# Dilated attention: the widest mask as rows of the maxima's product, two buffers for joined blocks, the last inverse by ScalarE

## The chip, the cores and the metric

The kernel runs on one core of a Trainium2 chip. The time is that of one launch on the device, in microseconds (us). All times inside the kernel are counted from the first instruction of the profiled execution. The engines work side by side and wait for each other by semaphores: TensorE (PE: matrix products; PEld: its weight loads), VectorE (DVE), ScalarE (ACT), GpSimd (POOL) and SyncE (SP), whose queue issues the loads. Matrix products land in eight banks of PSUM; the other tensors lie in SBUF.

## The reference

Two networks run one after the other. The first has two layers; a layer joins a latent attention and a dilated attention. Only the dilated attention is touched:

```python
DIL_PAIRS = ((128, 1), (512, 4), (2048, 16))
...
def banded_attention(q, k, v, half):
    ...
    valid = ((jnp.abs(qpos[:, :, None] - kpos[:, None, :]) <= half)
             & (kpos[:, None, :] >= 0) & (kpos[:, None, :] < L))
    s = jnp.einsum('nbqhd,nbkhd->nbhqk', qp, kw).astype(jnp.float32) * (Dh ** -0.5)
    s = jnp.where(valid[None, :, None], s, -jnp.inf)
    m = jnp.max(s, axis=-1, keepdims=True)
    e = jnp.exp(s - m)
    l = jnp.sum(e, axis=-1, keepdims=True)
    o = jnp.einsum('nbhqk,nbkhd->nbqhd', (e / l).astype(v.dtype), vw)
    lse = (m + jnp.log(l))[..., 0]
...
    alpha = jax.nn.softmax(jnp.stack(lses, axis=0), axis=0)
    out = jnp.einsum('gbsh,gbshd->bshd', alpha, jnp.stack(outs, axis=0).astype(jnp.float32))
```

There are 512 tokens, 8 heads of width 64 and three groups (dilation 1, 4 and 16), so the result is one softmax over the keys of all three groups: one maximum over the groups, one sum, one weighted mix of the values.

## The kernel before

Each layer has a stage `dilated_attention` between the projection (`project_in`) and the latent attention (`mla_attention`). A stage ends with a barrier of all engines. The order of instructions on each engine is that of the code; semaphores (`wait_ge`, `then_inc`) are the only links between engines.

A first part finds the maxima (TensorE L813 to L833, VectorE L943 and L947), and VectorE turns them into rows of bfloat16 parts, `negmax`, and the same rows with tokens ordered by class modulo 4, `negmax_c` (L954 to L959).

Then comes the loop that the change is about: rounds n = 0 to 16, round n working on pair n // 4 of heads and on block kind b = n % 4 (b = 0 and 1: the two key blocks of the narrow band; b = 2: dilation 4; b = 3: dilation 16, where a query sees every key of its own class modulo 16, so that in a block of one class modulo 4 the mask is p % 4 == f % 4). In a round TensorE does, in this order:

- `masked_scores(n)`: identity times mask, two products of 512 columns (L844), then eight products of keys and queries on top (L849). It waits for ScalarE's exponential of round n - 2.
- `shift_scores(n)`: selector `sel` times the rows of the maxima, two products (L861), so that the maximum is subtracted.
- in odd rounds from 3 on `weights((n - 3) // 2)`: eight products with ones (L907) that add up the exponentials of two rounds. They read `both`, the sum of the two blocks, which GpSimd makes (the "join", L805).
- `values(n - 1)`: eight products of values and exponentials (L896).

The last two rounds add up their exponentials without a join (L916).

ScalarE takes one exponential of 128x1024 per round (L990) into one of two halves of `pt`; from round 2 on it waits for the join that reads the half it overwrites. GpSimd's join number s reads the exponentials of rounds 2s and 2s + 1.

VectorE does two things in this loop. It folds chunks of the modulation weights (`ada.fold`, L683 and L686), ten half pairs dealt out as 3, 3, 2 and 2 over the pairs of heads; and for each pair, behind its folds, it takes the reciprocal of the sums (L973) and two products (L975, L977):

```python
                for pair in range(PAIRS):
                    for half in (range(0, 3), range(3, 6), range(6, 8), range(8, 10))[pair]:
                        ada.fold(dve, half)
                    ...
                    dve.wait_ge(used, 4 * pair + 4)
                    dve.wait_ge(totalled, 2 * pair + 2)
```

`totalled` counts the finished blocks of `weights`. `mixed` counts the second product of a pair; TensorE's `values` waits for it before it starts pair p in the bank of pair p - 2. After the loop TensorE adds up the folded modulations (L696, one part per pair of chunks, each behind its folds), and VectorE copies them out (L704) as its last instruction of the stage. SP loads ten chunks into a ring of four; from the fifth on a load waits for folds.

Of the kernel before, what the change touches and what calls it, by code (L numbers as in the profile page):

```python
# [17 lines left out]
BF16 = mybir.dt.bfloat16  # L18
# [7 lines left out]
P = 128  # L26
# [21 lines left out]
NEG = -1e30  # L48
DIL = (1, 4, 16)
# [685 lines left out]
def dilated_attention(nc, m, layer, a):  # L735
# [8 lines left out]
    with stage(nc, f"dil{layer}") as sem, ExitStack() as c:  # L744
# [4 lines left out]
        m.negmax_c = c.enter_context(nc.sbuf_tensor(f"dil_negmax_c{layer}", [96, T], BF16))  # L749
        zeroed, masked, picked = sem("zeroed"), sem("masked"), sem("picked")  # L750
        m.sel = c.enter_context(nc.sbuf_tensor(f"sel{layer}", [96, HEADS, P], BF16))
# [7 lines left out]
        mixed = sem("mixed")  # L759
# [14 lines left out]

        def near(h, i):
            return m.kd0[halves(h % 2), h // 2, i * P:i * P + 256]

        with nc.Block(no_gpsimd_drain=True) as block:
            @block.sync
            def _(sp):  # L780
# [3 lines left out]
                sp.dma_start(m.sel[:].bitcast(U16), a["sel"]).then_inc(picked, 16)  # L784
                sp.dma_start(first_uq(m), m.w_uq[bass.ds(layer, 1), 0].rearrange("l p n -> p (l n)"))\
# [5 lines left out]
            def _(pool):  # L791
                nc.gpsimd.memset(m.negmax[:], 0.0).then_inc(zeroed, 1)  # L792
                nc.gpsimd.memset(m.negmax_c[:], 0.0).then_inc(zeroed, 1)
# [7 lines left out]
                for step in range(2 * PAIRS - 1):  # L801
                    pool.wait_ge(weighed, 2 * step + 2)
                    if step:
                        pool.wait_ge(totalled, step)
                    nc.gpsimd.tensor_tensor(both[:], pt[:, 0:2], pt[:, 2:4], ALU.add).then_inc(joined, 1)  # L805

            @block.tensor
            def _(pe):
# [29 lines left out]
                def masked_scores(n):  # L838
# [4 lines left out]
                    for e in range(2):  # L843
                        nc.tensor.matmul(m.ps[:, 2 * (n % 2) + e], m.ident_b[:], m.mask_k[:, b],  # L844
                                         start=True, stop=False, skip_group_check=True)
                    for i in range(TT):
                        for e in range(2):
# [3 lines left out]
                                start=False, stop=False, skip_group_check=True)  # L851

                def shift_scores(n):
                    pair, b = n // 4, n % 4
                    if n == 0:
                        pe.wait_ge(picked, 16)
# [45 lines left out]
                def weights(step):  # L902
                    pair, g = step // 2, step % 2
                    pe.wait_ge(joined, step + 1)
                    for i in range(TT):
                        for e in range(2):
                            mm = nc.tensor.matmul(  # L907
                                m.own(m.ps[halves(e), 5 + 2 * (pair % 2)], g, i), m.ones[:, 0:DH],
                                both[:, e, i * P:i * P + P], start=g == 0 and i == 0, stop=g == 1 and i == TT - 1,
# [13 lines left out]
                for n in range(4 * PAIRS + 1):  # L923
# [4 lines left out]
                    if n >= 3 and n % 2:  # L928
                        weights((n - 3) // 2)
# [8 lines left out]
            def _(dve):  # L938
# [25 lines left out]
                for pair in range(PAIRS):  # L964
# [11 lines left out]
                    dve.wait_ge(divided, 2 * pair + 2)  # L976
# [4 lines left out]
            def _(act):  # L981
# [2655 lines left out]
```

## Time and profile before

| what | value |
|---|---|
| median of 3 runs (lowest to highest) | 2652.75 us (2652.6 to 2654.12) |
| the profiled execution | 2651.93 us |
| its span, first to last instruction | 2650.0 us |
| mean granted TensorE clock | 0.975 |
| dilated attention of layer 0 | about 308 to 407 us |
| dilated attention of layer 1 | about 841 to 940 us |

The span is the time between the first and the last instruction; what is left of the execution, 1.93 us, lies around it. The granted clock is the share of full TensorE speed (2.4 GHz) that the throttle let through; 0.50 means 1.2 GHz. Matrix products of a row are counted twice or more often in the trace where a float32 product takes several passes, so eight products of the code are sixteen instructions there.

### The profile page before, as it was taken

The numbers are of one execution on the slowest core, as the hardware profiler recorded it, in microseconds if no ns is written. First come the engines' busy times: TensorE is split into PE (matmuls) and PEld (weight loads), VectorE is DVE, ScalarE is ACT, GpSimd is POOL, SyncE is SP. The second block draws the span as 40 slices with busy tenths as digits, with TensorE's granted clock in tenths as the row PEclk, the third lists the DMA queues.
The fourth block names the chain that finished last, engine by engine and source line by source line (L and its number), as shares of the span: only waits on it lengthen the run. The fifth ranks groups of instructions, "written<-read, shape, count | busy, mean of one in ns | idle before, by whom it ended". The sixth has DMA issues, their size and how long they took to land. (4 is left out here: it accounts for less than half of the span.)

```text
span 2650.0 us, 43597 instructions
## 1 busy us (share of the span) xinstructions
PE 2505.1 (95%) x18620; PEld 1986.1 (75%) x18620; DVE 1564.5 (59%) x2233; ACT 959.7 (36%) x1435; POOL 334.1 (13%) x258
## 2 busy tenths in 40 slices
PE   6999999999999999999889897999999998999998
PEld 5888766678887666788668786788878766788786
DVE  5375378753753787645456565855556696655532
ACT  5223224552232245533444243433322423433321
POOL 1000030030000300300442230300003101100011
PEclk9999999999999999999889998999999998999999
DMA  4333223133332222222100001423334212223231
GB/s 152 96 95 96 97 96 130 59 115 97 99 94 102 97 112 77 94 100 97 65 6 4 3 4 62 179 98 100 119 153 183 64 58 72 88 96 96 85 127 51
DMA packets 56992, 239.38 MB, mean 90 GB/s; under 512 B 6560, under 2 KB 7328, under 8 KB 48224
## 3 DMA queue, kind: packets, MB, share of 16 engines
q1 hardware_dynamic: 56800, 236.61, 25.7%
q8 instruction: 147, 2.41, 0.4%
q14 instruction: 45, 0.37, 0.0%
HBM read 232.39 MB, written 4.19 MB: 89 GB/s over the span
## 5 line engine op out<-in xcount | busy, mean ns | idle before, releaser
L471 PE MATMUL banks<-h,head 128*128 128x512 f32 x1776 | 415.5, 390 | 0.0
L471 PEld LDWEIGHTS banks<-h,head 128*128 128x128 f32 x1776 | 333.0, 188 | 68.9
L471 PE MATMUL banks<-h,pin_pair 128*128 128x512 f32 x1488 | 345.2, 390 | 0.0
L471 PEld LDWEIGHTS banks<-h,pin_pair 128*128 128x128 f32 x1488 | 278.4, 188 | 57.3
L471 PE MATMUL banks<-h,ff_pair 128*128 128x512 f32 x1296 | 298.3, 389 | 0.0
L471 PEld LDWEIGHTS banks<-h,ff_pair 128*128 128x128 f32 x1296 | 243.3, 188 | 50.4
L458 DVE TENSOR_TENSOR head<-first,head 128x1024 fp32r<-128x1024 f32 x74 | 90.4, 1221 | 106.7 <-ACT head L450 106.7
L3142 DVE TENSOR_TENSOR ff<-ff_c,ff 128x512 fp32r<-128x512 f32 x42 | 29.1, 692 | 203.4 <-ACT ff L3130 203.4
L471 PE MATMUL banks<-h,pab_pair 128*128 128x512 f32 x504 | 116.2, 389 | 0.0
L450 ACT ACTIVATE head<-first 128x1024 fp32r<-128x1024 f32 x74 | 78.3, 1058 | 91.9 <-PE banks L471 91.9
L471 PEld LDWEIGHTS banks<-h,pab_pair 128*128 128x128 f32 x504 | 94.6, 188 | 19.6
L458 DVE TENSOR_TENSOR pin_pair<-first,pin_pair 128x1024 fp32r<-128x1024 f32 x34 | 41.7, 1225 | 90.7 <-ACT pin_pair L450 90.7
L1444 DVE SCALAR_TENSOR_TENSOR x<-banks,modf,x 128x512 f32<-128x512 f32 x28 | 20.9, 748 | 112.1 <-PE banks L490 112.1
L458 DVE TENSOR_TENSOR pin_pair<-pin_raw,pin_pair 128x1024 fp32r<-128x1024 f32 x32 | 39.2, 1225 | 79.6 <-ACT pin_pair L450 79.6
L3370 DVE SCALAR_TENSOR_TENSOR cd_acc<-b_hb,params,cd_acc 128x512 f32<-128x512 f32 x108 | 81.2, 751 | 3.6
L990 ACT ACTIVATE dil_pt<-banks 128x1024 f32<-128x1024 f32 x32 | 32.3, 1023 | 140.2 <-PE banks L861 109.4
L490 PE MATMUL banks<-ff,dn_low 128*128 128x512 f32 x352 | 82.4, 389 | 0.0
L2784 DVE COPY_PREDICATED ru_inv<-b_rp,banks 128x512 f32<-128x512 uint32 (+1 forms) x80 | 53.4, 674 | 48.3 <-PE banks L2590 48.0
L207 POOL TENSOR_TENSOR acc<-dn_sq 128x512 f32<-128x512 f32 x2 | 9.2, 4583 | 563.3 <-ACT dn_sq L195 563.3
L490 PEld LDWEIGHTS banks<-ff,dn_low 128*128 128x128 f32 x352 | 66.1, 188 | 13.7
L792 POOL MEMSET dil_negmax<- 96x512 bf16 x2 | 1.0, 521 | 569.2 <-POOLq L70 569.2
L406 PE MATMUL banks<-h,head 128*128 128x512 f32 x144 | 44.6, 452 | 27.1 <-PEq L70 27.1
(589 smaller groups left out, 4917.1 us busy)
## 6 DMA issues: line engine op xcount, KB each, us to landing
first<-in_w_in SPq DMA_DIRECT2D x64, 512.0 KB, 3.6
first<-in_ffn_up SPq DMA_DIRECT2D x56, 512.0 KB, 3.7
dn_raw<-in_ffn_down SPq DMA_DIRECT2D x16, 1408.0 KB, 6.9
dil_ring<-in_ada_w SPq DMA_DIRECT2D x20, 1024.0 KB, 7.0
pin_raw<-in_w_in SPq DMA_DIRECT2D x32, 512.0 KB, 3.5
ff_raw<-in_ffn_up SPq DMA_DIRECT2D x28, 512.0 KB, 3.6
mla_ada_ring<-in_ada_w SPq DMA_DIRECT2D x12, 1024.0 KB, 9.6
first<-in_ab_in SPq DMA_DIRECT2D x22, 512.0 KB, 3.3
```

The lines of the kernel that those rows point to most:

```text
L207: self.nc.gpsimd.tensor_tensor(self.m.acc[:, n], self.sq[:, 0, n] if k == 1 else self.m.acc[:, n], self.sq[:, k % 2, n], ALU.add).then_inc ...
L406: mm = nc.tensor.matmul(m.ps[:, 0], pair[0][a][:, k], self.to[:, b, k], start=k == 0 and i == 0, stop=k == KD - 1 and i == 2, skip_group_c ...
L450: nc.scalar.activation(pair[t % slots][0], ring.at(t), ACT.Copy).then_inc(rounded, 1)
L458: nc.vector.tensor_tensor(pair[t % slots][1], ring.at(t), pair[t % slots][0].bitcast(F32), ALU.subtract).then_inc(split, 1)
L471: mm = nc.tensor.matmul(bank, w(a, k), x(b, k), start=k == 0 and i == 0, stop=k == kt - 1 and i == 2)
L490: mm = nc.tensor.matmul(bank, w(1, k), x(0, k), start=False, stop=k == kt - 1)
L792: nc.gpsimd.memset(m.negmax[:], 0.0).then_inc(zeroed, 1)
L990: nc.scalar.activation(pt[:, s:s + 2], m.ps[:, s:s + 2], ACT.Exp, scale=scale)\
L1444: ins = nc.vector.scalar_tensor_tensor(m.x[:, j], m.ps[:, j % 4], gate[:, j:j + 1], m.x[:, j], ALU.mult, ALU.add)
L2784: nc.vector.copy_predicated(inv[:, i % 2, f:2, e], over(m.levels[:, d, l, f:2]), m.ps[:, 4 + e, 2 * f * P:].rearrange("p (k t n) -> p k t ...
L3142: chain.step(nc.vector.tensor_tensor(ff[:, 1, j], cv[:, j % 2], ff[:, 0, j].bitcast(F32), ALU.subtract))
L3370: ins = nc.vector.scalar_tensor_tensor(acc[:, k], hb[:, k, tap:tap + T], w[:, 4 * tap + k:4 * tap + k + 1], acc[:, k], ALU.mult, ALU.add)
```

## The change

Three edits, all in `dilated_attention` and its constants.

The mask of b = 3 is no longer multiplied in (identity times mask). The rows of the maxima get four more, one for each class of tokens modulo 4, holding 0 for the tokens of the class and -1e30 for the others; the selector gets four rows too that pick for key p the row p % 4. So the product that subtracts the maximum also subtracts the mask, and the two mask products of rounds 3, 7, 11 and 15 go. The class rows are loaded once per layer.

The joined blocks have two buffers in turn, `both` and a part of `m.first`, a weight buffer that other stages use. A join waits for the ones-products of two joins ago instead of the last one, and TensorE takes `weights` two rounds later.

For the last pair ScalarE makes the inverse of the sums as exp(-ln(sums)), and VectorE's reciprocal goes. ScalarE loads the table that has both functions at the head of the stage.

```diff
+CLASS_ROWS = 100
...
+        def joint(step):
+            if step % 2 == 0:
+                return both[:]
+            return m.first[:, 1].rearrange("p k w -> p (k w)").rearrange("p (e t) -> p e t", e=2)
...
+                sp.dma_start(m.negmax_c[96:CLASS_ROWS].bitcast(U16), a["class_rows"]).then_inc(picked, 16)
...
-                    if step:
-                        pool.wait_ge(totalled, step)
-                    nc.gpsimd.tensor_tensor(both[:], pt[:, 0:2], pt[:, 2:4], ALU.add).then_inc(joined, 1)
+                    if step >= 2:
+                        pool.wait_ge(totalled, step - 1)
+                    nc.gpsimd.tensor_tensor(joint(step), pt[:, 0:2], pt[:, 2:4], ALU.add).then_inc(joined, 1)
...
-                    for e in range(2):
+                    for e in range(2 if b < 3 else 0):
                         nc.tensor.matmul(m.ps[:, 2 * (n % 2) + e], m.ident_b[:], m.mask_k[:, b],
...
-                                start=False, stop=False, skip_group_check=True)
+                                start=b == 3 and i == 0, stop=False, skip_group_check=True)
...
+                    rows = CLASS_ROWS if b == 3 else 96
                     for e in range(2):
-                        mm = nc.tensor.matmul(m.ps[:, 2 * (n % 2) + e], m.sel[:, 2 * pair + e, :],
-                                              (m.negmax if b <= 1 else m.negmax_c)[:],
+                        mm = nc.tensor.matmul(m.ps[:, 2 * (n % 2) + e], m.sel[0:rows, 2 * pair + e, :],
+                                              (m.negmax if b <= 1 else m.negmax_c)[0:rows],
...
-                    if n >= 3 and n % 2:
-                        weights((n - 3) // 2)
+                    if n >= 5 and n % 2:
+                        weights((n - 5) // 2)
+                    if n == 4 * PAIRS - 1:
+                        weights(2 * PAIRS - 2)
...
-                    nc.vector.reciprocal(rec[:], sums).then_inc(divided, 1)
-                    dve.wait_ge(divided, 2 * pair + 1)
+                    if pair < PAIRS - 1:
+                        nc.vector.reciprocal(rec[:], sums).then_inc(divided, 1)
+                        dve.wait_ge(divided, 2 * pair + 1)
+                    else:
+                        dve.wait_ge(inverted, 2)
...
+                nc.scalar.preload_act_table_set(LN_EXP)
...
+                act.wait_ge(totalled, 2 * PAIRS)
+                act.wait_ge(mixed, PAIRS - 1)
+                nc.scalar.activation(rec[:], m.ps[:, 7], ACT.Ln).then_inc(inverted, 1)
+                act.wait_ge(inverted, 1)
+                nc.scalar.activation(rec[:], rec[:], ACT.Exp, scale=-1.0).then_inc(inverted, 1)
...
+    for r in range(4):
+        sel[96 + r, :, r::4] = 1.0
+    c["class_rows"] = half_words(np.where(np.arange(T)[None, :] % 4 == np.arange(4)[:, None], 0.0, NEG)
+                                 .astype(np.float32))
```

What stands on TensorE in rounds 3 and 4 before (L844 masks, L849 scores, L861 shift, L907 ones-products, L896 values):

```order
L844 MATMUL banks<-mask_k,ident_b 128x512 x2
L849 MATMUL banks<-b_qd,b_kd 128x128 x8
L861 MATMUL banks<-dil_negmax_c,sel 128x512 x2
L907 MATMUL banks<-dil_both,ones 64x128 x8
L896 MATMUL banks<-dil_pt,b_vd 64x128 x8
L844 MATMUL banks<-mask_k,ident_b 128x512 x2
L849 MATMUL banks<-b_qd,b_kd 128x128 x8
L861 MATMUL banks<-dil_negmax,sel 128x512 x2
L896 MATMUL banks<-dil_pt,b_vd 64x128 x8
```

And in rounds 3 to 5 of the changed kernel, where lines have moved by some ten (L851 masks, L856 scores, L869 shift, L915 ones-products, L904 values):

```order
L856 MATMUL banks<-b_qd,b_kd 128x128 x8
L869 MATMUL banks<-dil_negmax_c,sel 128x512 x2
L904 MATMUL banks<-dil_pt,b_vd 64x128 x8
L851 MATMUL banks<-mask_k,ident_b 128x512 x2
L856 MATMUL banks<-b_qd,b_kd 128x128 x8
L869 MATMUL banks<-dil_negmax,sel 128x512 x2
L904 MATMUL banks<-dil_pt,b_vd 64x128 x8
L851 MATMUL banks<-mask_k,ident_b 128x512 x2
L856 MATMUL banks<-b_qd,b_kd 128x128 x8
L869 MATMUL banks<-dil_negmax,sel 128x512 x2
L915 MATMUL banks<-dil_both,ones 64x128 x8
L904 MATMUL banks<-dil_pt,b_vd 64x128 x8
```

Round 3 has lost its masks and its ones-products; the first ones-products stand in round 5.

On TensorE at the end of the loop, round 15 and 16 and the modulation sums, before:

```order
L844 MATMUL banks<-mask_k,ident_b 128x512 x2
L849 MATMUL banks<-b_qd,b_kd 128x128 x8
L861 MATMUL banks<-dil_negmax_c,sel 128x512 x2
L907 MATMUL banks<-dil_both,ones 64x128 x8
L896 MATMUL banks<-dil_pt,b_vd 64x128 x8
L916 MATMUL banks<-dil_pt,ones 64x128 x8
L896 MATMUL banks<-dil_pt,b_vd 64x128 x8
L916 MATMUL banks<-dil_pt,ones 64x128 x8
L696 MATMUL banks<-ones,dil_ada_acc 128x1 x20
```

And in the changed kernel:

```order
L856 MATMUL banks<-b_qd,b_kd 128x128 x8
L869 MATMUL banks<-dil_negmax_c,sel 128x512 x2
L915 MATMUL banks<-first,ones 64x128 x8
L915 MATMUL banks<-dil_both,ones 64x128 x8
L904 MATMUL banks<-dil_pt,b_vd 64x128 x8
L925 MATMUL banks<-dil_pt,ones 64x128 x8
L904 MATMUL banks<-dil_pt,b_vd 64x128 x8
L925 MATMUL banks<-dil_pt,ones 64x128 x8
L697 MATMUL banks<-ones,dil_ada_acc 128x1 x20
```

Round 15 has two blocks of ones-products; the first of them (`first`) completes the sums of pair 2, which used to be complete in round 13.

On VectorE from pair 2's reciprocal on, before:

```order
L973 RECIPROCAL dil_rec<-banks 128x512
L975 TENSOR_TENSOR dil_rec<-dil_rec,b_mix 128x512
L977 TENSOR_TENSOR b_mix<-banks,dil_rec 128x512
L683 TENSOR_SCALAR dil_ada_acc<-dil_ring_2375,sc 128x256 x2
L686 SCALAR_TENSOR_TENSOR dil_ada_acc<-dil_ring_2375,sc,dil_ada_acc 128x256 x14
L973 RECIPROCAL dil_rec<-banks 128x512
L975 TENSOR_TENSOR dil_rec<-dil_rec,b_mix 128x512
L977 TENSOR_TENSOR b_mix<-banks,dil_rec 128x512
L704 COPY mod<-banks 128x20
```

And in the changed kernel:

```order
L985 RECIPROCAL dil_rec<-banks 128x512
L989 TENSOR_TENSOR dil_rec<-dil_rec,b_mix 128x512
L991 TENSOR_TENSOR b_mix<-banks,dil_rec 128x512
L684 TENSOR_SCALAR dil_ada_acc<-dil_ring_2375,sc 128x256 x2
L687 SCALAR_TENSOR_TENSOR dil_ada_acc<-dil_ring_2375,sc,dil_ada_acc 128x256 x14
L989 TENSOR_TENSOR dil_rec<-dil_rec,b_mix 128x512
L991 TENSOR_TENSOR b_mix<-banks,dil_rec 128x512
L705 COPY mod<-banks 128x20
```

The order is the same but for the last reciprocal, which is gone. The last folds still stand behind pair 2's reciprocal.

## Rows read from the trace of the kernel before

**Rows 1.** The page, part 1: busy time, share and instructions of each engine.

```profile
PE 2505.1 (95%) x18620; PEld 1986.1 (75%) x18620; DVE 1564.5 (59%) x2233; ACT 959.7 (36%) x1435; POOL 334.1 (13%) x258
```

**Rows 2.** Timeline (start, us, engine, line) of layer 0's ramp; layer 1's first join.

```profile
342.85 1.94 ACT L990 ACTIVATE dil_pt<-banks 128x1024 f32<-128x1024 f32 x2 [30.63 <-PE banks L861]
343.93 1.97 PE L896 MATMUL banks<-dil_pt,b_vd 128*64 128x128 f32 x16 [0.26 <-ACT dil_pt L990]
344.87 8.49 POOL L805 TENSOR_TENSOR dil_both<-dil_pt 128x1024 f32<-128x1024 f32 x1 [31.52 <-ACT dil_pt L990]
348.70 2.45 DVE L686 SCALAR_TENSOR_TENSOR dil_ada_acc<-dil_ring,sc,dil_ada_acc 128x256 f32<-128x256 f32 x6
353.41 1.09 PE L907 MATMUL banks<-dil_both,ones 128*64 128x128 f32 x16 [1.05 <-POOL dil_both L805]
353.48 1.94 ACT L990 ACTIVATE dil_pt<-banks 128x1024 f32<-128x1024 f32 x2 [8.69 <-POOL dil_both L805]
354.55 1.09 PE L896 MATMUL banks<-dil_pt,b_vd 128*64 128x128 f32 x16
...
877.70 8.48 POOL L805 TENSOR_TENSOR dil_both<-dil_pt 128x1024 f32<-128x1024 f32 x1 [31.76 <-ACT dil_pt L990]
```

**Rows 3.** Timeline of TensorE: rounds 5, 7, 15 and the modulation sums.

```profile
360.93 1.09 PE L907 MATMUL banks<-dil_both,ones 128*64 128x128 f32 x16
...
366.03 0.60 PE L844 MATMUL banks<-mask_k,ident_b 128*128 128x512 bf16 x2
366.56 1.16 PE L849 MATMUL banks<-b_qd,b_kd 64*128 64x128 f32 x16
...
368.19 1.09 PE L907 MATMUL banks<-dil_both,ones 128*64 128x128 f32 x16
...
397.22 1.09 PE L907 MATMUL banks<-dil_both,ones 128*64 128x128 f32 x16
...
401.74 4.63 PE L696 MATMUL banks<-ones,dil_ada_acc 128*128 128x1 f32 x40
```

**Rows 4.** Timeline of VectorE and of GpSimd's joins, from pair 0's reciprocal on.

```profile
362.14 3.36 DVE L973 RECIPROCAL dil_rec<-banks 128x512 f32<-128x512 f32 x1 [10.99 <-PE banks L907]
362.19 2.35 POOL L805 TENSOR_TENSOR dil_both<-dil_pt 128x1024 f32<-128x1024 f32 x1 [4.35 <-ACT dil_pt L990]
366.87 5.34 DVE L686 SCALAR_TENSOR_TENSOR dil_ada_acc<-dil_ring,sc,dil_ada_acc 128x256 f32<-128x256 f32 x8
369.44 2.49 POOL L805 TENSOR_TENSOR dil_both<-dil_pt 128x1024 f32<-128x1024 f32 x1 [4.90 <-ACT dil_pt L990]
376.70 3.79 POOL L805 TENSOR_TENSOR dil_both<-dil_pt 128x1024 f32<-128x1024 f32 x1 [4.77 <-ACT dil_pt L990]
378.20 3.34 DVE L973 RECIPROCAL dil_rec<-banks 128x512 f32<-128x512 f32 x1
383.43 7.72 DVE L686 SCALAR_TENSOR_TENSOR dil_ada_acc<-dil_ring,sc,dil_ada_acc 128x256 f32<-128x256 f32 x14
391.16 3.36 DVE L973 RECIPROCAL dil_rec<-banks 128x512 f32<-128x512 f32 x1
401.95 3.35 DVE L973 RECIPROCAL dil_rec<-banks 128x512 f32<-128x512 f32 x1
405.33 0.69 DVE L975 TENSOR_TENSOR dil_rec<-dil_rec,b_mix 128x512 f32<-128x512 f32 x1
406.67 0.17 DVE L704 COPY mod<-banks 128x20 f32<-128x20 f32 x1
```

**Rows 5.** Stretches (us, PE, PEld, DVE, ACT, POOL busy, then granted clock).

```profile
1498.95:1501.68 2.73, 0.00 (x1) 0.03 (x1) 1.91 (x4) 0.00 (x0) 0.03 (x1) 1.00 0.00 0
1501.95:1505.35 3.40, 3.40 (x36) 3.07 (x38) 0.00 (x0) 1.79 (x3) 1.72 (x2) 0.50 0.00 0
1951.97:1957.60 5.63, 3.33 (x15) 2.79 (x16) 4.01 (x3) 1.05 (x2) 0.00 (x0) 1.00 0.37 128
342.00:348.20 6.20, 5.94 (x34) 3.40 (x34) 6.20 (x19) 1.94 (x2) 3.33 (x1) 0.50 0.01 3
```

More of the change, by code:

```diff
@@ L748, in dilated_attention @@
         m.negmax = c.enter_context(nc.sbuf_tensor(f"dil_negmax{layer}", [96, T], BF16))
-        m.negmax_c = c.enter_context(nc.sbuf_tensor(f"dil_negmax_c{layer}", [96, T], BF16))
+        m.negmax_c = c.enter_context(nc.sbuf_tensor(f"dil_negmax_c{layer}", [CLASS_ROWS, T], BF16))
         zeroed, masked, picked = sem("zeroed"), sem("masked"), sem("picked")
-        m.sel = c.enter_context(nc.sbuf_tensor(f"sel{layer}", [96, HEADS, P], BF16))
+        m.sel = c.enter_context(nc.sbuf_tensor(f"sel{layer}", [CLASS_ROWS, HEADS, P], BF16))
         mx = c.enter_context(nc.sbuf_tensor(f"dil_mx{layer}", [P, GROUPS, TT, HEADS], F32))
@@ L758, in dilated_attention @@
             sem(x) for x in ("shifted", "weighed", "used", "divided", "own"))
-        mixed = sem("mixed")
+        mixed, inverted = sem("mixed"), sem("inverted")
         lowsq, lowsum, columned, columns_out = sem("lowsq"), sem("lowsum"), sem("columned"), sem("columns_out")
@@ L792, in _ @@
                 nc.gpsimd.memset(m.negmax[:], 0.0).then_inc(zeroed, 1)
-                nc.gpsimd.memset(m.negmax_c[:], 0.0).then_inc(zeroed, 1)
+                nc.gpsimd.memset(m.negmax_c[0:96], 0.0).then_inc(zeroed, 1)
                 pool.wait_ge(lowsq, 2)
@@ L855, in shift_scores @@
                     if n == 0:
-                        pe.wait_ge(picked, 16)
+                        pe.wait_ge(picked, 32)
                         pe.wait_ge(split, 1)
@@ L908, in weights @@
                                 m.own(m.ps[halves(e), 5 + 2 * (pair % 2)], g, i), m.ones[:, 0:DH],
-                                both[:, e, i * P:i * P + P], start=g == 0 and i == 0, stop=g == 1 and i == TT - 1,
+                                joint(step)[:, e, i * P:i * P + P], start=g == 0 and i == 0,
+                                stop=g == 1 and i == TT - 1,
                                 skip_group_check=True)
@@ L972, in _ @@
                         dve.wait_ge(mixed, pair)
-                    nc.vector.reciprocal(rec[:], sums).then_inc(divided, 1)
-                    dve.wait_ge(divided, 2 * pair + 1)
+                    if pair < PAIRS - 1:
[3 more added lines that the diff above has]
+                        dve.wait_ge(inverted, 2)
                     nc.vector.tensor_tensor(rec[:], rec[:], place, ALU.mult).then_inc(divided, 1)
-                    dve.wait_ge(divided, 2 * pair + 2)
+                    dve.wait_ge(divided, 2 * pair + (2 if pair < PAIRS - 1 else 1))
                     nc.vector.tensor_tensor(place, mixes, rec[:], ALU.mult).then_inc(mixed, 1)
@@ L3487, in constants @@
     c = {"ident": np.eye(P, dtype=np.float32)}
-    sel = np.zeros((96, HEADS, P), np.float32)
+    sel = np.zeros((CLASS_ROWS, HEADS, P), np.float32)
     for part in range(3):
```

## The prediction

> **What bounds the kernel now.** The page's first part comes first: TensorE is busy 95% of the span and VectorE 59% [rows 1]. That is an average over stages, so the stage that the change touches is read by itself, in the timeline of layer 0's dilated attention (308 to 407 us). It has three parts.
>
> Until round 3 a ramp: the first join on GpSimd starts at 344.87 and lasts 8.49 us, where an undisturbed one lasts 2.35 [rows 2, 4]. VectorE's folds run without a break until 348.70 + 2.45 = 351.15, and the join ends 2.2 us after that: it got nothing done while they ran. ScalarE's third exponential needs the join (idle 8.69), and TensorE needs that exponential: it idles 1.05 us, computes its first eight ones-products (1.09 us) exactly while ScalarE works, and goes on at 354.55 [rows 2].
>
> From 354.55 TensorE has no gap: one ones-block (a "slot" below) every odd round, from 360.93 in round 5 to 397.22 in round 15, so (397.22 - 360.93)/5 = 7.26 us for two rounds [rows 3].
>
> The stage's end is on VectorE as well. Its chain is: reciprocal of a pair's sums, two products, folds, next reciprocal. The three reciprocals from 378.20 start right after folds, and the last folds end at 401.95, when TensorE's own loop is ending too: its 40 modulation sums start at 401.74, and their last part needs the last folds [rows 3, 4]. Then come reciprocal, products and copy, until 406.67 + 0.17 = 406.84. So two chains arrive together, and a change that delays either one is paid.
>
> **The change, part by part** (layer 0; layer 1's first join took 8.48, so I double the sum [rows 2]).
>
> *Masks of b = 3.* Two 128x512 products go in rounds 3, 7, 11, 15. A pair of them takes 366.56 - 366.03 = 0.53 us [rows 3]. In round 3 TensorE waits for ScalarE anyway, so nothing is gained there; without that cover it would be 0.53 more. Slots move to: round 7, 368.19 - 0.53 = 367.66; round 11, 382.71 - 1.06 = 381.65; round 13, 388.91; round 15, 397.22 - 1.59 = 395.63. The four further rows of the selector cost a matrix product no columns: nothing.
>
> *Ones-products two rounds later.* In round 3 they leave a place where they were free, and round 15 gets two blocks. TensorE's loop still ends no later than 401.74 - 1.59 + 1.09 = 401.24. What matters is who waits for them. VectorE's reciprocal of pair p waits for that pair's second block, formerly in round 4p+5, now in round 4p+7. It started 362.14 - 360.93 = 1.21 us after its slot [rows 3, 4]; now it starts at 367.66 + 1.21 = 368.87, and the chain moves by 6.73 us. Everything behind it on VectorE moves along: the folds of pairs 1 to 3, and through them the loads of chunks 6 to 9, which wait for folds on SP's queue (they have a whole pair's time, some 14 us, until they are used).
>
> How much of the 6.73 reaches pair 2's reciprocal? At the most all: 391.16 + 6.73 = 397.89. At the least what TensorE allows: 395.63 + 1.21 = 396.84. The 1.05 between them hang on joins. A join that meets folds either takes its turn and holds VectorE for about 2.1 (369.44, beside eight folds in 5.34, where six took 2.45 at 348.70; and again inside the 7.72 of fourteen folds at 383.43, which take 5.5 undisturbed) or is held itself until the folds stop (8.49, 3.79) [rows 2, 4]. Round 9's join meets the folds as round 7's did before (the chain hung on slot 5 then and on slot 7 now, and the next slot follows 7.26 us later in both) and should take its turn. Round 11's comes 0.53 earlier in the folds than 376.70 did, and should be held until pair 1's reciprocal at 378.20 + 6.73 = 384.93, ending at 387.2. Pair 3's first values in round 13 want pair 1's products one block behind that round's slot, at 388.91 + 0.8 to 1.1; they are done at 384.93 + 4.73 (below) = 389.66: a tie, nothing or 0.1 lost. Round 13's join starts near 390.15, just when folds begin; I can't tell which way it goes, and take the middle, 397.4.
>
> *Inverse by ScalarE for the last pair.* VectorE's reciprocal, 405.33 - 401.95 = 3.38 us, goes. Logarithm and exponential of 128x512 are two ScalarE operations; the nearest rows are two exponentials of twice the width in 1.94 [rows 2], so 1 to 2 us. They can start when pair 2's products are done (397.4 + 4.73 = 402.1) and end by 404.1, beside the last folds. Nothing on the path. Without that cover they would cost up to 2.
>
> *Last part.* From pair 2's reciprocal to the next folds is 366.87 - 362.14 = 4.73; the last folds take 401.95 - (391.16 + 4.73) = 6.06; products and copy take 406.84 - 405.33 = 1.51 [rows 4]. New end: 397.4 + 4.73 + 6.06 + 1.51 = 409.7, bounds 409.1 and 410.2, against 406.84: 2.3 to 3.4, taken as 2.8 later per layer. Put differently: 6.73 later, 3.38 saved at the end, up to 1.05 absorbed.
>
> *Table and loads.* The exponentials' table load moves ahead of the squares: GpSimd's sums of squares come 1 to 2 us later, but are wanted only when the maxima are through, and ScalarE stands idle for 30.63 us ahead of its first exponential at 342.85 [rows 2]. The four class rows are one more small load on SP's queue, ahead of chunks that are first used at about that time, 30 us later. GpSimd's join may now run one block further ahead, but its wait falls in the same slot as before (two rounds later, one block less to wait for). All nothing.
>
> *TensorE's clock.* In round 3 the wait now has no ones-products in it. It lasts from 353.41 - 1.05 - 0.53 = 351.83 to 354.55, 2.7 us. Elsewhere in this trace a gap of 2.73 (1498.95 to 1501.68) is followed by a stretch granted 0.50 (1.2 GHz) up to 1505.35, while over a gap of 2.30 and the products behind it (1951.97 to 1957.60, 3.33 of 5.63 busy) the granted clock stayed 1.00 [rows 5]; behind the 1.05 of today eight value products take the short 1.09 [rows 2]. At 0.50 eight value products took 1.97 instead of 1.09 [rows 2, 5], so 3.4 us do the work of 1.9. The stretch may begin inside the wait; I take 3.2 us of it, 1.4 us lost, with a chance of 3 in 4. TensorE has no slack there, and VectorE's chain hangs on slot 7, so it is paid whole. Bounds 0 and 1.5.
>
> **Sum.** (2.8 + 1.4) x 2 = 8.4. The profiled execution took 2651.93 us, so 2660.3; the median of the runs is 0.82 above it, so about 2661.
>
> **A rule against it.** The 8.49 says that a held join waits for the whole run of folds [rows 2]. The Trainium skill, SBUF — State Buffer, section Who interferes with whom, says that whoever issues first has the shared port pair for its whole instruction, which would let a join in after one fold. The 2.49 and the 8.49 are then one for it and one against. By rows the sum is 2661; by the rule round 11's join is let in too, and it is 2665.2, the third rival's time.
>
> **Rivals.**
> 1. *No fall of the clock.* For it: the gap is no longer than the 2.73 that was followed by a fall, and 2.30 cost nothing. Sum 2.8 x 2 = 5.6: 2658.4. Chance 0.25.
> 2. *Not slower: the first join takes its turn.* At 344.87 it was held, others were not. If its arrival, which ScalarE's first two exponentials set, falls differently against the folds, it ends 2.5 us after it starts, at 347.4, ScalarE's third exponential no longer waits for it, and TensorE's values(2) follow round 3's shift at 351.83 instead of starting at 354.55: 2.7 earlier, no wait, no fall of the clock. That cancels 2.7 of the 2.8 in each layer: 2652.9. The point is whether that join ends before about 350.8, one exponential (0.97) ahead of 351.83. Against it: nothing ahead of the join has changed, and both layers show it held. Chance 0.1.
> 3. *Round 11's join takes its turn too.* VectorE's chain is then 2.1 later, pair 1's products come at 391.8, and TensorE's round 13, which wants them by 390, waits about 2, so both chains are some 2 us later. (2.8 + 2 + 1.4) x 2 = 12.4: 2665.2. Its place among the folds speaks against it. Chance 0.12.
> 4. *VectorE has slack that I don't see*, and the stage ends with TensorE: loop 0.5 to 0.8 earlier, last copy after the sums. 1 to 1.6 in all: 2651.5. Against: the reciprocals follow the folds directly. Chance 0.08.
>
> **How the numbers follow.** The forecast has 0.45. The range 2655.5 to 2667 leaves out rivals 2 and 4 (0.18) and holds the bounds of the others: below, rival 1 with 2.3 per layer and a little more; above, rival 3 with the port's dearer case. A measurement of this kernel tells about 0.2% from no change, here 5.3 us: 2658.1 and above. Rival 1 lies astride that bound, three fifths above. Slower: 0.45 + 0.12 + 0.15 = 0.72, less a little for what I have not thought of: 0.70. Same: 0.26. Faster: 0.04.
>
> **What would show it.** In the changed kernel: TensorE's wait in round 3 near 2.7 us and a granted 0.50 after it; pair 0's reciprocal behind round 7's slot, some 6.7 us later than now (8 with the slow stretch); pair 2's behind round 15's; the last folds after TensorE's loop, and its last modulation sums waiting for them; no reciprocal at the end, ScalarE's two operations beside folds; stage ends 3 to 4 us later in each layer. Wrong if the folds end by 402 again, or if the first join is short.

## The result: slower, and the profile after

The changed kernel takes 2663.48 us (median of 6 runs, 2659.0 to 2667.44) where the kernel before takes 2652.68 beside it (6 runs, 2649.9 to 2655.12): a ratio of 1.0039, 95% interval 1.0029 to 1.005, or 8 to 13 us. That is inside the range and on the side that was given the most chance, 2.5 us above the 2661 forecast.

The profiled execution took 2659.0 us. Part 1 of its page (busy time of each engine) stands beside [rows 1] and tells almost nothing:

```profile
PE 2496.8 (94%) x18604; PEld 1981.6 (75%) x18604; DVE 1557.6 (59%) x2231; ACT 961.7 (36%) x1439; POOL 336.0 (13%) x258
```

TensorE has the 16 mask products fewer (4 rounds, 2 products, 2 layers), and works 8 us less in a kernel that is slower. So again the stage has to be read. The timeline of the changed kernel, layer 0's dilated attention: the ramp, then reciprocals and joins, then the end.

```profile
343.10 1.94 ACT L1005 ACTIVATE dil_pt<-banks 128x1024 f32<-128x1024 f32 x2 [30.82 <-PE banks L869]
...
345.11 8.48 POOL L812 TENSOR_TENSOR dil_both<-dil_pt 128x1024 f32<-128x1024 f32 x1 [30.41 <-ACT dil_pt L1005]
...
354.79 1.68 PE L904 MATMUL banks<-dil_pt,b_vd 128*64 128x128 f32 x16 [2.80 <-ACT dil_pt L1005]
...
356.40 1.04 PE L851 MATMUL banks<-mask_k,ident_b 128*128 128x512 bf16 x2
...
370.67 3.36 DVE L985 RECIPROCAL dil_rec<-banks 128x512 f32<-128x512 f32 x1 [19.27 <-PE banks L915]
...
377.96 2.49 POOL L812 TENSOR_TENSOR dil_both<-dil_pt 128x1024 f32<-128x1024 f32 x1 [4.90 <-ACT dil_pt L1005]
...
384.69 4.33 POOL L812 TENSOR_TENSOR first<-dil_pt 128x1024 f32<-128x1024 f32 x1 [4.23 <-ACT dil_pt L1005]
...
386.73 3.34 DVE L985 RECIPROCAL dil_rec<-banks 128x512 f32<-128x512 f32 x1
...
391.94 2.35 POOL L812 TENSOR_TENSOR dil_both<-dil_pt 128x1024 f32<-128x1024 f32 x1 [2.92 <-ACT dil_pt L1005]
391.96 7.75 DVE L687 SCALAR_TENSOR_TENSOR dil_ada_acc<-dil_ring,sc,dil_ada_acc 128x256 f32<-128x256 f32 x14
...
399.64 3.34 DVE L985 RECIPROCAL dil_rec<-banks 128x512 f32<-128x512 f32 x1
...
402.90 3.87 PE L697 MATMUL banks<-ones,dil_ada_acc 128*128 128x1 f32 x32
...
404.53 0.60 ACT L1009 ACTIVATE dil_rec<-banks 128x512 f32<-128x512 f32 x1 [5.89 <-DVE b_mix L991]
404.88 5.62 DVE L687 SCALAR_TENSOR_TENSOR dil_ada_acc<-dil_ring,sc,dil_ada_acc 128x256 f32<-128x256 f32 x14
405.16 0.63 ACT L1011 ACTIVATE dil_rec<-dil_rec 128x512 f32<-128x512 f32 x1
...
410.55 1.87 PE L697 MATMUL banks<-ones,dil_ada_acc 128*128 128x1 f32 x8 [3.78 <-DVE dil_ada_acc L687]
411.13 0.69 DVE L991 TENSOR_TENSOR b_mix<-banks,dil_rec 128x512 f32<-128x512 f32 x1
412.46 0.18 DVE L705 COPY mod<-banks 128x20 f32<-128x20 f32 x1 [0.63 <-PE banks L697]
```

Four things are to be seen against [rows 2 to 4]. The first join is held as before, and TensorE's wait in round 3 is now one piece of 2.80 us. Pair 0's reciprocal has gone from 362.14 to 370.67, and VectorE stands idle for 19.27 us ahead of it. Fourteen of the last sixteen folds start at 404.88, when TensorE's loop is over. And the copy at the end waits for TensorE (0.63), whose last eight sums are slow. Stretches of the same trace (busy time of PE, PEld, DVE, ACT and POOL, then the granted clock) say why those are slow:

```profile
355.20:358.50 3.30, 3.30 (x26) 2.13 (x23) 0.00 (x0) 0.45 (x1) 2.34 (x1) 0.50 0.00 0
...
402.90:406.77 3.87, 3.87 (x34) 3.78 (x32) 3.80 (x10) 1.23 (x2) 0.00 (x0) 0.95 0.00 0
406.77:410.55 3.78, 0.00 (x1) 0.00 (x0) 3.78 (x11) 0.00 (x0) 0.00 (x0) 0.50 0.00 0
...
414.40:420.00 5.60, 5.55 (x13) 4.41 (x14) 4.70 (x8) 3.12 (x5) 0.00 (x0) 0.50 0.92 294
```

TensorE was granted 0.50, 1.2 GHz, behind the wait of round 3. It was granted 0.50 again from 406.35 on, when its first 32 sums were nearly done (the 0.95 is their mean), so ahead of the wait for the last folds and not because of it. This second slow stretch lasts through that wait and into the next stage, the latent attention, until 420.0. The kernel before starts its latent attention at 0.50 too, but only until 413.1:

```profile
408.60:413.10 4.50, 4.47 (x11) 3.55 (x12) 3.28 (x5) 1.68 (x2) 0.00 (x0) 0.50 0.98 315
413.10:425.00 11.90, 11.90 (x58) 10.00 (x57) 11.53 (x25) 8.21 (x14) 0.00 (x0) 1.00 1.01 412
```

From SyncE's barrier at the start of a stage to that at its end, the dilated attention took 99.52 and 99.80 us in the two layers before and 105.25 and 105.10 now (5.73 and 5.30 more); the latent attention behind it 100.31 and 100.11 before and 101.18 and 101.01 now (0.87 and 0.90 more). That is 12.8 us. All other stages together, which the change doesn't touch, were 5.6 us shorter in this execution, and in the profiles of the twelve experiments they were 0.5 to 5.9 shorter: the one profile of before had the longest of all. So stages are compared below by their own lengths, and whole kernels by the ratio over many runs. One of the eleven executions of e3 below was slow (2711.8 us, at a granted clock of 0.905); its ratio leaves it out.

### The profile page after: what moved, and what is told of

Read it like the earlier page. It is cut to its first block and busy times, and to the rows that moved or that the text cites. A ratio compares the mean times of both kernels' runs of the same rounds, so it can differ in the third digit from the quotient of the medians.

```text
span 2657.2 us, 43571 instructions
## 1 busy us (share of the span) xinstructions
PE 2496.8 (94%) x18604; PEld 1981.6 (75%) x18604; DVE 1557.6 (59%) x2231; ACT 961.7 (36%) x1439; POOL 336.0 (13%) x258
## 5 line engine op out<-in xcount | busy, mean ns | idle before, releaser
L459 DVE TENSOR_TENSOR pin_pair<-pin_raw,pin_pair 128x1024 fp32r<-128x1024 f32 x32 | 39.2, 1226 | 79.6 <-ACT pin_pair L451 79.6
```

The lines of the kernel that those rows point to most:

```text
L459: nc.vector.tensor_tensor(pair[t % slots][1], ring.at(t), pair[t % slots][0].bitcast(F32), ALU.subtract).then_inc(split, 1)
```

## The experiments

Theory A is that of the prediction: VectorE's chain hangs on the round in which a pair's ones-products stand, and TensorE's long wait for the first join, with the slow clock behind it, is paid as well. Rivals stand in each expectation. Stage lengths are those of layers 0 and 1 in the one profile of each kernel.

| kernel | median us | ratio to before (95%) | dilated attention, us |
|---|---|---|---|
| before | 2651.2 to 2652.7 | 1 | 99.5, 99.8 |
| changed | 2663.5 | 1.0039 (1.0029 to 1.005) | 105.2, 105.1 |
| e1 old rounds | 2649.4 | 0.9991 (0.9982 to 1.0) | 99.3, 99.6 |
| e2 buffers and rounds alone | 2668.2 | 1.0063 (1.005 to 1.0075) | 108.2, 108.4 |
| e3 masks alone | 2651.8 | 0.9999 (0.999 to 1.0008) | 100.8, 99.5 |
| e4 inverse alone | 2652.1 | 1.0004 (0.9995 to 1.0012) | 100.7, 99.5 |
| e5 first ones-products in the wait | 2658.6 | 1.0021 (1.001 to 1.0031) | 104.0, 102.7 |
| e6 first join let in | 2650.7 | 0.9996 (0.9987 to 1.0005) | 100.6, 100.0 |
| e7 e1 and e6 | 2639.3 | 0.9952 (0.994 to 0.9964) | 95.3, 95.8 |
| e8 e1, folds between joins | 2640.8 | 0.9954 (0.994 to 0.9967) | 95.7, 95.7 |
| e9 folds ahead | 2645.9 | 0.9977 (0.9969 to 0.9986) | 99.2, 99.1 |
| e10 before, first join let in | 2648.2 | 0.9987 (0.9978 to 0.9996) | 97.3, 99.8 |
| e11 e7 without the inverse | 2641.9 | 0.9963 (0.9951 to 0.9976) | 97.5, 96.8 |
| e12 products between sums | 2664.1 | 1.004 (1.0028 to 1.0053) | 105.6, 104.5 |

**e1, the old rounds.** Of the changed kernel, only the place of the ones-products is put back; two buffers, masks and inverse stay.

```diff
-                    if n >= 5 and n % 2:
-                        weights((n - 5) // 2)
-                    if n == 4 * PAIRS - 1:
-                        weights(2 * PAIRS - 2)
+                    if n >= 3 and n % 2:
+                        weights((n - 3) // 2)
```

> The changed kernel with the ones-products back in their old rounds (masks gone, two buffers, inverse by ScalarE all kept). Theory A (the two rounds' delay of the ones-products moves VectorE's whole chain, and the last folds behind it set the stage's end): pair 0's reciprocal is back near 362.1, there is no 2.7 us wait without work in round 3 and no fall of the clock after it, so the 10.8 us lost go away. What is left hangs on round 7's join, which comes 0.53 earlier in the folds (at 368.9): if it is let in, the stage ends with TensorE's loop and its sums, 2 us earlier than before, and the time is near 2648.7; if the folds hold it until 376.1, TensorE waits 3.5 us in round 9 for it, and the time is 2656 to 2659. Rival B (the loss comes from the class rows or ScalarE's inverse, not from the delay): no change against the changed kernel, 2663.

Measured 2649.4: the whole loss is gone. Its timeline, layer 0, and the first ones-products of layer 1:

```profile
353.28 1.09 PE L915 MATMUL banks<-dil_both,ones 128*64 128x128 f32 x16 [1.62 <-POOL dil_both L812]
...
362.02 3.36 DVE L983 RECIPROCAL dil_rec<-banks 128x512 f32<-128x512 f32 x1 [10.99 <-PE banks L915]
...
400.00 6.28 PE L697 MATMUL banks<-ones,dil_ada_acc 128*128 128x1 f32 x40
...
406.31 0.18 DVE L705 COPY mod<-banks 128x20 f32<-128x20 f32 x1 [3.19 <-PE banks L697]
...
886.09 1.09 PE L915 MATMUL banks<-dil_both,ones 128*64 128x128 f32 x16 [1.76 <-POOL dil_both L812]
```

Pair 0's reciprocal is back at 362. The end now belongs to TensorE: VectorE's copy waits 3.19 us for 40 sums that took 6.28, where they took 4.63 in [rows 3]: here the clock fell to 0.50 at 402.7, among the sums. The expected end 2 us earlier than before did not come. And theory A's "no fall of the clock" holds for round 3 of layer 0 alone: in layer 1 TensorE waited 1.76 there and was granted 0.50 behind it.

**e2, buffers and late rounds alone.** The kernel before with `joint`, the join's wait for the block before last and the late rounds; masks and VectorE's reciprocal stay.

> The kernel before with two things alone: two buffers for joined blocks and ones-products two rounds later (masks stay, VectorE's reciprocal stays). Theory A: VectorE's chain moves by a whole 7.26 us, all of it reaches the end, joins meet the folds as before; with the last modulation sums at 1.2 GHz (0.65) and the slow start of the next stage (0.9) that is 8.8 per layer, 2670.3, and 2673 if the clock falls after the wait in round 3 as well (the wait is 2.2 us here). Rival B (the ones-products are TensorE's work only, and only the one block more in round 15 counts): 0.8 to 1.1 per layer, about 2654.6.

Measured 2668.2, 2.1 us below the expected range, on theory A's side. The clock did fall behind round 3's wait in both layers (waits of 2.69 and 2.30), so the expected case is the one of 2673, and theory A priced the whole 4.8 too high. The stage is 8.7 and 8.6 us longer in the two layers. Its reciprocals in layer 0:

```profile
369.76 3.36 DVE L980 RECIPROCAL dil_rec<-banks 128x512 f32<-128x512 f32 x1 [19.55 <-PE banks L912]
...
398.77 3.36 DVE L980 RECIPROCAL dil_rec<-banks 128x512 f32<-128x512 f32 x1
409.56 3.35 DVE L980 RECIPROCAL dil_rec<-banks 128x512 f32<-128x512 f32 x1
```

Each is 7.6 later than in [rows 4], in a stage that began 1.05 us earlier in this profile, so 8.7 later in the stage: 7.26 for two rounds, and 1.4 that fit the slow stretch behind round 3's wait. The whole chain is delayed, and nothing absorbs it. The change's other edits take back 3 us per layer of this.

**e3, masks alone.** Class rows and the mask products of b = 3, nothing else.

> The kernel before with the first edit alone (class rows in the maxima's product, two mask products fewer in rounds 3, 7, 11 and 15). Theory A (VectorE's chain of folds and reciprocals sets the end of the stage, TensorE has slack in it): TensorE's loop is up to 1.6 us shorter per layer, but pair 0's reciprocal stays near 362.1, since round 3's masks were hidden in the wait for the first join, and the stage ends within 0.5 us of where it did: 2651.5 to 2653, the same as before within 0.1%. Rival F (the products taken away count in full): 4 x 0.53 x 2 = 4.2 us less, 2648.5. Rival G (joins come 0.5 us earlier among the folds and one that was let in is now held for a whole run of folds): a join of 6 to 8.5 us stands behind round 7, 9 or 11 and the stage ends 1 to 2.5 us later per layer, 2654 to 2657.

Measured 2651.8, no change: TensorE's time in these rounds is slack, as theory A says. (Layer 0's 100.8 holds a stretch at 0.50, from 353.3 to 356.7, behind a wait of 2.04 in round 3; layer 1 waited 1.42 there and has none.)

**e4, inverse alone.** ScalarE's logarithm and exponential for the last pair, nothing else.

> The kernel before with ScalarE's inverse for the last pair alone. Theory A: in the kernel before VectorE's tail and TensorE's forty modulation sums end together (406.75 and 406.37), so the 3.38 us of the reciprocal are hidden by the sums, and 0.2 per layer remain: 2652.3, the same. Rival C (VectorE's tail alone sets the end, so the inverse is worth its 3.38 wherever it stands): 2646.

Measured 2652.1, no change. Round 3's wait and the end, layer 0:

```profile
352.22 1.85 PE L907 MATMUL banks<-dil_both,ones 128*64 128x128 f32 x16 [1.97 <-POOL dil_both L805]
...
401.90 4.62 PE L696 MATMUL banks<-ones,dil_ada_acc 128*128 128x1 f32 x40
...
406.56 0.18 DVE L704 COPY mod<-banks 128x20 f32<-128x20 f32 x1 [1.74 <-PE banks L696]
```

The reciprocal is gone, but the copy waits 1.74 us for the sums; layer 1's stage is 0.3 shorter than before, layer 0's is 1.2 longer. The edit touches nothing in round 3, and yet TensorE waited 1.97 us there in layer 0 and was granted 0.50 behind it (352.4 to 355.8), where the kernel before waited 1.05 and kept 1.00: the ramp's own slow stretch ended 39.2 us into the stage in this profile, against 40.6 before, so TensorE reached its wait for the held join sooner. So the fall in round 3 differs between layers and executions of the same code. The 3.38 that the inverse saves counts only where VectorE ends last.

**e5, the first ones-products in the wait.** The changed kernel with `weights(0)` left in round 3, where TensorE stands idle; the others stay late.

```diff
+                    if n == 3:
+                        weights(0)
-                    if n >= 5 and n % 2:
+                    if n >= 7 and n % 2:
                         weights((n - 5) // 2)
```

> The changed kernel with its first block of ones-products left in round 3, in TensorE's wait; all others stay two rounds later. Theory A: the wait is broken, so no 0.50 after it (1.5 per layer), and round 5 has no block, so slot 7 and VectorE's chain behind it come 0.85 earlier as well; joins meet the folds as in the changed kernel. 2.4 per layer less: 2658.7. If the fall of the clock is not what the wait costs (rival D), only 0.85 per layer: 2661.8.

Measured 2658.6, the time of theory A, but its mechanism came in one layer alone. In layer 1 TensorE waited 1.46 us and kept 1.00, and the stage is 2.4 shorter than in the changed kernel (102.7 against 105.1). In layer 0 it waited 2.05 and was granted 0.50 from 353.2 to 356.5, and the stage is 1.2 shorter (104.0 against 105.2). The 1.1 us between the two gains is an estimate of what the slow stretch costs. The stages gained 3.6 us in this profile and the medians 4.9, so that the time fits theory A so closely is luck in part.

**e6, the first join let in.** The changed kernel, but VectorE waits for the first join before its second half pair of folds, so that no folds run beside it.

```diff
                     for half in (range(0, 3), range(3, 6), range(6, 8), range(8, 10))[pair]:
+                        if half == 1:
+                            dve.wait_ge(joined, 1)
```

> The changed kernel, but VectorE waits for the first join before its second half pair of folds, so that join finds no folds beside it. Theory A (the first join's 8.5 us behind the folds makes TensorE wait in round 3, the wait is paid whole and brings the slow clock): the join takes about 2.4 us and ends near 347.4, values(2) follow round 3's shift with no wait over 1 us and no 0.50 stretch, pair 0's reciprocal stands near 366.5 instead of 370.67, and the stage ends 4.3 us earlier in each layer: 2663 - 8.7 = 2654.5. VectorE loses the 2.4 us it waits there, but it stands idle for 19 us ahead of that reciprocal. Rival H (the end hangs on the folds, and folds that start later cost what they wait): gain at most 4.3 - 2.4 = 1.9 per layer, 2659. Rival I (the wait in round 3 does not count): 2663.

Measured 2650.7, even lower than expected. Layer 0:

```profile
344.62 2.43 POOL L812 TENSOR_TENSOR dil_both<-dil_pt 128x1024 f32<-128x1024 f32 x1 [30.32 <-ACT dil_pt L1007]
...
365.61 3.36 DVE L987 RECIPROCAL dil_rec<-banks 128x512 f32<-128x512 f32 x1 [12.37 <-PE banks L915]
...
394.59 3.35 DVE L987 RECIPROCAL dil_rec<-banks 128x512 f32<-128x512 f32 x1
...
407.41 0.18 DVE L705 COPY mod<-banks 128x20 f32<-128x20 f32 x1 [0.63 <-PE banks L697]
```

The join takes 2.43 instead of 8.48, and every later point is 5.05 earlier (399.64 to 394.59, 412.46 to 407.41), 0.4 of it because the stage began so much earlier in this profile. TensorE has no wait left in round 3. One wait on VectorE, which costs it 2.24 us in a place where it has more than 12 to spare, gives back what the late rounds cost.

**e7, both.** e1 with the wait of e6.

> The changed kernel with its ones-products back in the old rounds (as in the first of these experiments, 2649.4) and VectorE waiting for the first join before its second half pair of folds. Theory A: the join takes 2.4 us instead of 8.5, the wait of 1.6 us in round 3 goes, and with it what the loop lost there: 1.6 to 1.9 us per layer less, 2645.6 to 2646.2. Rival I (round 3's wait is absorbed later): 2649.4. Rival J (what comes earlier makes later joins meet the folds and be held for 6 to 8 us): 2650 to 2653.

Measured 2639.3, the fastest kernel of the study: 0.5% below before. It gained 3.7 to 4 us per layer over e1 where 1.6 to 1.9 were expected.

```profile
343.36 2.85 POOL L812 TENSOR_TENSOR dil_both<-dil_pt 128x1024 f32<-128x1024 f32 x1 [29.91 <-ACT dil_pt L1005]
...
358.28 3.36 DVE L985 RECIPROCAL dil_rec<-banks 128x512 f32<-128x512 f32 x1 [5.87 <-PE banks L915]
...
396.25 4.92 PE L697 MATMUL banks<-ones,dil_ada_acc 128*128 128x1 f32 x40
...
401.20 0.18 DVE L705 COPY mod<-banks 128x20 f32<-128x20 f32 x1 [1.82 <-PE banks L697]
```

The rest is clock, by these rows. In layer 1 e1 waited 1.76 us in round 3 and was granted 0.50 from 887.5 on; e7 has neither. In layer 0 the 40 sums took 4.92 instead of 6.28, and the ramp's first products ran at 1.00 in this profile, which the edit does not explain.

**e8, folds between joins.** e1 with the half pairs dealt out as 4, 2, 2, 2 and waits for joins 1, 2, 4 and 6 ahead of half pairs 1, 3, 5 and 7.

> The old rounds for the ones-products, with the folds dealt out as 4, 2, 2 and 2 half pairs and VectorE waiting for joins 1, 2, 4 and 6 ahead of half pairs 1, 3, 5 and 7, so that joins 1, 2, 4 and 6 meet no folds (in the run with the first join alone they took 2.85, 3.60, 2.67 and 2.35 us). Theory A (with the first join short TensorE has no wait over 0.7 us left in the loop, and the stage ends with its loop and its modulation sums): at most the second join's 1.2 us are won, 2637 to 2640 against the 2639.3 of that run. Rival L (VectorE's waits push its reciprocals, on which TensorE's values wait): TensorE waits 1.5 us in round 9, as in the run with 6, 2, 2 and 0, and the time is 2641 to 2643.

Measured 2640.8, between the two expected times, and e7 again within the intervals. All seven joins took 2.35 to 2.91 us in both layers, but with the first one short TensorE has no wait left that the others could cause. The wait in round 9 that rival L needs is not there.

**e9, folds ahead.** The changed kernel with the half pairs dealt out as 6, 2, 2 and 0 and waits for joins 1, 2 and 3, so that no folds stand behind pair 2's reciprocal.

> The changed kernel with the ten half pairs of folds dealt out as 6, 2, 2 and 0 over the pairs of heads instead of 3, 3, 2 and 2, and VectorE waiting for joins 1, 2 and 3 ahead of half pairs 1, 3 and 5. No folds stand behind pair 2's reciprocal any more. Theory A (in the changed kernel the end is pair 2's late reciprocal, then 4.7 us of reciprocal and products, then 6 us of folds): with the folds gone from there the end falls to about where pair 3's sums and ScalarE's two operations let it, near 405 instead of 412.6, and the first join is short too: 4.3 us from the first join as in its sister run and about 4 more, 2646 to 2649. Rival K (the last folds are not what sets the end, TensorE's sums and ScalarE's inverse are): no more than the sister run with the first join alone, 2654.5.

Measured 2645.9, as theory A says, and 4.8 below e6. Not all of that is theory A's: it had the two stages some 8.3 us shorter each than in the changed kernel, and they are 6.1 and 6.0 shorter. Layer 0's end:

```profile
394.48 3.36 DVE L987 RECIPROCAL dil_rec<-banks 128x512 f32<-128x512 f32 x1 [0.84 <-issue]
...
398.68 6.66 PE L697 MATMUL banks<-ones,dil_ada_acc 128*128 128x1 f32 x40
...
405.38 0.18 DVE L705 COPY mod<-banks 128x20 f32<-128x20 f32 x1 [3.18 <-PE banks L697]
```

The stage is 1.5 and 0.9 us shorter than in e6: the folds behind pair 2's reciprocal did set the end. Now the sums do, and they run slow (6.66), which keeps the rest. The other half of the 4.8 lies in stages that the edit doesn't touch. (In this kernel the third join was held for 5.21 us, beside folds that it had not met before.)

**e10, the kernel before with the first join let in.** The two lines of e6 alone.

> The kernel before with one wait more: VectorE waits for the first join before its second half pair of folds; none of the three edits. Theory A: the first join takes 2.4 to 2.9 us instead of 8.5, TensorE's 1.6 us of waits in round 3 go, VectorE's chain from pair 0's reciprocal on is 1.6 to 2.5 earlier, and the last reciprocal on VectorE still sets the end: 3.2 to 5 us less than before in the two layers, 2646.5 to 2648.5, so that the three edits are worth 7 to 9 us to a kernel with a short first join. Rival M (the wait alone is the whole gain, the edits are worth nothing): 2639 to 2641. Rival I (round 3's wait is absorbed later): 2651.5.

Measured 2648.2. So the wait alone gives some 3.5 us (in this profile 2.3 in layer 0, while in layer 1 slow sums, 6.32 us, took it back at the end), and the edits, with the old rounds, 9 more (e7). By the ratios the wait alone is worth 3.4 us (1.1 to 5.8), the edits with the old rounds alone 2.4 (e1, 0 to 4.8), and both together 12.7 (9.5 to 15.9), more than the sum. That fits two chains that end the stage together, of which each removes one; part of it is the clock, which cost e1 and e10 slow sums.

**e11, e7 without ScalarE's inverse.**

> The fastest kernel so far (old rounds, first join let in: 2639.3) with the last pair's inverse back on VectorE. Theory A (there TensorE's sums end 3.2 us after VectorE's last folds; a reciprocal of 3.36 us and products of 1.4 put the copy at 402.8 instead of 401.2): 1.6 us later per layer, 2642.5. Rival N (TensorE's modulation sums set the end alone): no change, 2639.3. Rival O (the inverse by ScalarE is worth its whole 3.4 us per layer): 2646.

Measured 2641.9, 2.6 above e7, with intervals that overlap. The stage is 2.3 and 0.9 us longer than in e7, and the copy no longer waits for TensorE. In the kernel that is short elsewhere the inverse pays, by these profiles about 1.6 us per layer, not its whole 3.4.

**e12, products between the sums.** The changed kernel with a wide product between its one-column sums, to hold the clock.

```diff
                     ada.sum(pe, pair)
+                    for _ in range(4 if pair < 4 else 0):
+                        nc.tensor.matmul(m.ps[:, 1], m.ident_b[:], m.mask_k[:, 0],
+                                         start=True, stop=True, skip_group_check=True)
```

> The changed kernel with four products more (identity times mask, 512 columns, into a bank that nobody reads) behind each of the first four blocks of the modulation sums, 16 in all, some 3.5 us at full clock, in the 3.78 us in which TensorE waits for the last folds. Theory A (the fall of the clock between the sums costs the last eight sums 0.9 us and the next stage's start 0.9 us per layer): TensorE stays at 1.00 or falls later, the last sums take about 1 us, and the time is 1.3 to 3.5 us less than the changed kernel's 2663.5: 2660 to 2662. Rival P (one-column products let the clock fall all the same): the products run at half speed, the last sums start up to 2.5 us later, 2664 to 2668.

The time, 2664.1, shows no gain and lies in rival P's range. The timeline and a stretch:

```profile
399.42 3.35 DVE L988 RECIPROCAL dil_rec<-banks 128x512 f32<-128x512 f32 x1
...
410.33 1.05 PE L697 MATMUL banks<-ones,dil_ada_acc 128*128 128x1 f32 x8 [0.70 <-DVE dil_ada_acc L687]
...
411.52 0.17 DVE L705 COPY mod<-banks 128x20 f32<-128x20 f32 x1
```

```profile
402.69:411.40 8.71, 7.92 (x57) 6.03 (x56) 8.61 (x21) 1.23 (x2) 0.00 (x0) 1.00 0.00 0
```

The clock stayed at 1.00, the last sums took 1.05 instead of 1.87, and from pair 2's reciprocal to the end of the copy there are 12.27 us instead of 13.00. So rival P's mechanism falls all the same. The latent attention was shorter in layer 0 alone (100.2 and 101.0, against 101.2 and 101.0). In this profile round 3's wait was longer (3.60 in layer 0) and so was the stretch at 0.50 about it (352.6 to 359.4, against 355.2 to 358.6), which ate the stage's gain there. What remains, some 2 us in all, is less than the interval tells; the time is inconclusive.

## Why the prediction was right, and where it was off

- *Masks.* This was right: there is no gain in round 3, and alone they change nothing (e3).
- *Ones-products two rounds later.* This was right, and three pairs of kernels show it: putting the products back takes away the whole loss (e1 against the changed kernel, 12.7 us by the ratios), moving them alone costs 16 to 17 (e2), and with the first join let in they cost 11.4 (e6 against e7). This execution's stage began 0.25 us later than before's (first exponential 343.10 against 342.85 [rows 2]). Pair 0's reciprocal came at 370.67; the forecast, 368.87 + 1.4 + 0.25, is 370.52. Pair 1's came at 386.73, forecast 386.58.
- *Joins.* Round 9's was let in (2.49), round 11's held until that reciprocal (4.33), as forecast. Round 13's was let in, beside folds of 7.75, the dearer of the two cases that were left open: pair 2's reciprocal came at 399.64, 0.6 behind the middle that was taken and 0.1 behind the bound. The Trainium skill's rule (SBUF — State Buffer, section Who interferes with whom, stated there of VectorE's modes with two ports) would have let round 11's in after one fold; the 4.33 says it was not, and the row decides.
- *Inverse.* This was right: it takes 0.60 + 0.63 us on ScalarE, beside the folds. It pays here because VectorE's folds end last in this kernel; e4 shows it worth nothing where TensorE's sums do. Its worth here is nearer 2.7 than 3.38, since the copy now waits 0.63 for TensorE; this is an estimate from these two numbers, as no run takes the inverse alone out of the changed kernel.
- *TensorE's clock.* The fall came in both layers, behind waits of 2.80 and 2.64 us. It cost 370.67 - 0.25 - 368.87 = 1.55 in layer 0, against 1.4. The trace before had shown a gap of 2.30 without a fall [rows 5]; in round 3 itself falls came behind 1.76 (e1), 1.97 (e4), 2.04 (e3), 2.05 (e5) and 2.30 (e2), and none behind 1.62 (e1), 1.46 (e5) and 1.42 (e3). From the trace before, the chance of 3 in 4 was about all that could be read.
- *Last part.* This was mis-sized: products and copy were to take 1.51 behind the folds. They took 412.64 - 410.42 = 2.2, 0.7 more per layer, because the last eight sums ran at 0.50 and took 1.87 (e12, at 1.00, saves 0.73). The wait of 3.78 us is not the reason: the clock had fallen at 406.35, among the 32 sums ahead of it, and in layer 1 at 945.66, 0.1 us behind them. The trace before could have shown it: there too the clock fell among the forty sums, at 406.3, when they were all but done and it cost the stage nothing. The prediction said that the last sums would be held back until the folds end, and did not price the clock that they would then run at.
- *The next stage.* This was missing: it takes 0.9 more in each layer. That it starts at 0.50 is not new; the slow stretch now lasts until 7.0 and 7.4 us after the stage's start in the two layers, where it lasted 5.9 and 5.5 before. How much of the 0.9 is due to the change is open: this stage took 100.0 to 101.3 in the profiles of the experiments, whose edits don't touch it, and e6 has 100.0 in one layer (slow for 4.5) and 101.2 in the other (slow for 7.6).
- *The sum.* 4.2 per layer was forecast; 5.3 to 5.7 was measured in the stage and 0.9 behind it. The median rose by 10.8, not by 12.8; this profile's other stages can't tell where the 2 went, as they vary by several us from run to run. All that was mis-sized erred the same way, and the forecast is 2.5 us low.

Of the rivals, the first fell with the clock, the second with the 8.48 of the first join, the third with the 4.33, the fourth with the last folds, which end at 410.50 when TensorE has been waiting for them since 406.77, and with e1. The second named the right lever: e6 makes it true by one wait, and its 2650.7 is near that rival's 2652.9.

## What to carry to other kernels

When a product is moved to "a place where there is room", ask first which engine waits for its result: here TensorE's slots were free, and VectorE's chain hung on them. A long instruction on one engine can be held for the whole of a run of short ones on another, as the join was by the folds (8.48 us against 2.43 in e6); one wait that keeps the run away while it works gave back what the late rounds cost (e6). A saving on an engine counts only while that engine ends the stage, so price a set of edits in the state that they leave together (e4 against e11).

## What the runs showed of the hardware

A join on GpSimd that meets VectorE's folds either works in 2.35 to 2.67 us, and the folds lose some 2.1 us, or is held and ends some 2.2 us after they stop (8.48, 5.21, 4.33); both occur within one profile, and what decides between them no run shows. In the forty one-column products of the sums the granted clock fell while TensorE worked without a break: they took 4.63, 4.92, 6.28 and 6.66 us in different runs, by where among them it fell, and it stayed at 1.00 with wide products between them (e12).
